# Expert results scattered by indirect stores to two rows per token, and combined once behind all passes

**Trace summary.** One profiled execution on the slowest core, in us unless ns is written; L12 is line 12 of the kernel. 1 busy time (PEld: TensorE's weight loads), 2 busy tenths in 40 slices (PEclk: granted clock), 3 DMA queues, 4 the chain that ended last, 5 costly groups with the idle time before them and its releaser, 6 DMA issues.

```text
span 2919.6 us, 38568 instructions
## 1 busy us (share of the span) xinstructions
PE 2739.3 (94%) x16323; PEld 2136.3 (73%) x16323; DVE 905.7 (31%) x1621; ACT 399.6 (14%) x773; POOL 282.6 (10%) x161
## 2 busy tenths in 40 slices
PE   7899999999999999999999988999989999989898
PEld 4466665589999999999998855555555655555787
DVE  2433334468866544544420020000000100000212
ACT  2211111212222000000010020000000000000312
POOL 0000000155556000200010000000000000000100
PEclk9999999999999999999999999999999999999999
DMA  5363444324333333333355159999999999999521
GB/s 144 119 180 93 145 140 125 100 84 123 114 104 116 116 116 116 116 116 116 116 163 216 58 203 423 428 425 425 425 427 420 423 424 426 422 428 407 205 82 44
DMA packets 224920, 647.59 MB, mean 222 GB/s; under 512 B 7804, under 2 KB 196756, under 8 KB 205908
## 3 DMA queue, kind: packets, MB, share of 16 engines
q1 hardware_dynamic: 209904, 598.89, 54.1%
q0 software_dynamic: 6528, 27.56, 3.0%
q10 hardware_dynamic: 8394, 19.79, 1.7%
HBM read 616.18 MB, written 30.04 MB: 221 GB/s over the span
## 4 chain that ended last, share of the span: by engine, by line
PE 83%; DMA 11%; DVE 2%; ACT 1%; issue 1%; SPq 0%; DVEq 0%; POOL 0%; ACTq 0%; POOLq 0%
PE bank L1572 29%; PE bank L1481 14%; DMA arena<-in_w_exp_down_dram 10%; PE bank L1746 9%; PE bank L1731 8%; PE bank L1710 6%; PE bank L1772 6%; PE bank L1670 6%; PE bank L1541 1%; DMA arena<-in_w_in_dram 1%; PE bank L1776 1%; PE bank L1546 0%; PE bank L1527 0%; DMA arena<-in_x_prompt_dram 0%; DVE arena L1302 0%
## 5 line engine op out<-in xcount | busy, mean ns | idle before, releaser
L1572 PEld LDWEIGHTS bank<-arena 128*128 128x128 f32 x5376 | 875.7, 190 | 9.0 <-issue 4.5
L1572 PE MATMUL bank<-arena 128*128 128x192 f32 x5376 | 878.4, 326 | 2.9 <-issue 2.3
L1731 PE MATMUL bank<-arena 128*64 128x256 f32 x4096 | 451.8, 380 | 24.2 <-DVE arena L1302 16.6
L1481 PE MATMUL bank<-arena 128*128 128x384 f32 x1280 | 420.0, 490 | 14.2 <-DMA arena<-in_w_in_dram 12.9
L1731 PEld LDWEIGHTS bank<-arena 128*64 128x64 f32 x4096 | 298.8, 137 | 177.0 <-issue 28.6
L1481 PEld LDWEIGHTS bank<-arena 128*128 128x128 f32 x1280 | 244.3, 192 | 187.7 <-DMA arena<-in_w_in_dram 13.5
L1746 PE MATMUL bank<-arena 128*64 128x512 f32 x1024 | 252.3, 650 | 54.3 <-DMA arena<-in_w_exp_down_dram 43.4
L1746 PEld LDWEIGHTS bank<-arena 128*64 128x64 f32 x1024 | 78.9, 149 | 207.2 <-issue 207.2
L576 POOL TENSOR_TENSOR arena<-arena 128x1024 f32<-128x1024 f32 x72 | 191.5, 2659 | 152.0 <-DMA arena<-in_w_in_dram 138.8
L1710 PEld LDWEIGHTS bank<-arena 128*128 128x128 f32 x1632 | 186.3, 194 | 17.1 <-issue 13.0
L1710 PE MATMUL bank<-arena 128*128 128x128 f32 x1632 | 189.5, 278 | 4.0 <-ACT arena L853 4.0
(11 more groups left out here) (341 smaller groups left out, 1609.1 us busy)
## 6 DMA issues: line engine op xcount, KB each, us to landing
arena<-in_w_exp_gate_dram SPq DMA_DIRECT2D x32, 4096.0 KB, 16.0
arena<-in_w_exp_up_dram SPq DMA_DIRECT2D x32, 4096.0 KB, 17.4
arena<-in_w_exp_down_dram SPq DMA_DIRECT2D x32, 4096.0 KB, 19.0
arena<-in_w_in_dram SPq DMA_DIRECT2D x48, 2048.0 KB, 8.3
arena<-in_w_out_m_dram SPq DMA_DIRECT2D x8, 2048.0 KB, 8.1
arena<-in_w_out_r_dram SPq DMA_DIRECT2D x8, 2048.0 KB, 8.3
arena<-in_w_o_dram SPq DMA_DIRECT2D x8, 2048.0 KB, 8.3
expert_rows<-arena ACTq DMA_DIRECT2D x64, 256.0 KB, 10.6
```

The source lines that it names most:

```text
L1481: last = mm(banks[(m + c) % 2][:, 0:T], w[:, k, c * 128:(c + 1) * 128], xnT[:, k, :], start=(k == 0), stop=(k == KC - 1))
L1572: last = mm(bank, stationary[:, k, :], moving[:, k, :], start=(k == 0), stop=(k == HK - 1))
L1731: last = mm(banks[2 * x + i][h * SLOTS:(h + 1) * SLOTS, 0:FF // 2], xe[:, k, x * SLOTS:(x + 1) * SLOTS], w[:, k, h * (FF // 2):(h + 1) * ( ...
```

**Starting point.**

| what | before |
|---|---|
| time, median of 3 (lowest to highest) | 2922.82 us (2916.18 to 2925.36) |
| profiled execution, its span | 2921.11 us, 2919.6 us |
| TensorE busy, share of the span | 2739.3 us, 94% |
| VectorE, ScalarE, GpSimd busy | 905.7, 399.6, 282.6 us |
| DMA in the slices from 1752 us to 2628 us | 9 tenths or more, 420 to 428 GB/s |
| DMA in the last four slices (from 2628 us) | 407, 205, 82, 44 GB/s |
| matmuls of the gate and up products (L1731) | 4096, 451.8 us busy |
| matmuls of the down products (L1746) | 1024, 252.3 us busy |

**Task.**

```python
def _hier_moe(x2, w_rg, b_rg, w_re, b_re, w_gate, w_up, w_down):   # x2: 384 x 2048, 32 experts, hidden size 512
    g_prob = softmax(x2 @ w_rg + b_rg)
    g_w, g_idx = lax.top_k(g_prob, 1)
    e_logit = take_along_axis((x2 @ w_re + b_re).reshape(T, 4, 8), g_idx[:, :, None], axis=1)[:, 0]
    e_w, e_local = lax.top_k(softmax(e_logit), 2)
    e_w = e_w / sum(e_w)
    weight, expert = g_w * e_w, g_idx * 8 + e_local
    ...
    def expert_block(args):
        rows, e = args
        xb = x2[rows]
        return (silu(xb @ w_gate[e]) * (xb @ w_up[e])) @ w_down[e]
    ...
    contrib = ys[dest] * weight[order][:, None]
    return zeros_like(x2).at[token].add(contrib)
```

**Change tried.** Each result row goes straight to the place of its token: the table is now indexed by 2 x token + (0 for the first choice, 1 for the second), in half rows of 4 KB. TensorE multiplies `pick` with a small matrix of row numbers (`pair_rows`), which leaves for each slot its row number, and 0 for an empty slot; VectorE adds a constant that puts an empty slot out of bounds. GpSimd issues one indirect store an expert, with a bounds check that drops rows out of bounds. The gathers, the slot numbers and the per-pass weights go away; once behind all passes SyncE loads the table in six plain loads, each half the columns of a tile with both rows of a token, and VectorE adds them. The order of a pass no longer has a wait on the combination, and the loads of `p_in` share the semaphore of the loads of `x_res`.

```diff
@@ SyncE
             with sp.Fori(1, n_pass * NE) as n:
-                sp.wait_ge(comb_done, (n // NE) * COMB + COMB + 1)
-                sp.sem_inc(wait_stop, 1)
                 load_expert(n % NE, n)
...
             load_ple(0, 1)
+            sp.wait_ge(yrow_free, n_pass * NE + 1)
+            sp.sem_inc(wait_stop, 1)
+            for t in range(NT):
+                for half in range(2):
+                    cols_of = slice(half * (D // 2), (half + 1) * (D // 2))
+                    sp.dma_start(cg[t][:, :, cols_of], y_d[256 * t:256 * t + 256, :].rearrange("(p k) d -> p k d", k=2)[:, :, cols_of]
+                                 ).then_inc(comb_in[2 * t + half], 16)
@@ GpSimd
             with pool.Fori(0, n_pass) as p:
-                for h in range(2):
-                    pool.wait_ge(yrow_out[h], p * (16 * NE) + 16 * NE + 1)
-                pool.wait_ge(e_step, p * (4 * NE) + 4 * NE + 4)
-                for n in range(2 * NT):
...
-                    pool.indirect_dma_start(out=cg[n], out_offset=None, in_=y_d[:, :],
-                                            in_offset=bass.IndirectOffsetOnAxis(ap=ridx_col(n % 2, n // 2), axis=0)).then_inc(comb_in[n], 16)
+                with pool.Fori(0, PAIRS) as q:
+                    for x in range(2):
+                        E = p * NE + 2 * q + x
+                        pool.wait_ge(rows_ready, p * PAIRS + q + 1)
+                        pool.wait_ge(dn_free, 2 * E + 4)
                         pool.sem_inc(wait_stop, 1)
+                        pool.indirect_dma_start(out=y_halves, out_offset=bass.IndirectOffsetOnAxis(ap=row_i[:, x:x + 1], axis=0),
+                                                in_=yrow.rearrange("p j c -> p (j c)"), in_offset=None,
+                                                bounds_check=4 * T - 1, oob_is_err=False).then_inc(yrow_out, 16)
+                        pool.wait_ge(yrow_out, 16 * E + 16)
+                        pool.sem_inc(yrow_free, 1)
@@ ScalarE
                             if j == 0:
-                                for h in range(2):
-                                    act.wait_ge(yrow_out[h], 16 * E + 1)
+                                act.wait_ge(yrow_free, E + 1)
                             A(yrow[:, j, :], banks[6 + j][:, :], ACT.Copy).then_inc(dn_free, 1)
-                        act.wait_ge(dn_free, 2 * E + 4)
-                        for h in range(2):
-                            act.dma_start(y_d[ds((2 * q + x) * SLOTS, SLOTS), :].rearrange("s (h j c) -> h s j c", j=2, h=2)[h],
-                                          yrow[h * SLOTS:(h + 1) * SLOTS, :, :]).then_inc(yrow_out[h], 16)
@@ VectorE
             def next_pick(q):
+                V.tensor_copy(pair_rows, row_of[:, :, ds(q * 2, 2)] if not isinstance(q, int) else row_of[:, :, 2 * q:2 * q + 2])
...
+            V.memset(half_col[0:64, :], float(ABSENT))
+            V.memset(half_col[64:128, :], float(ABSENT + 1))
+            link(STT(row_of, oh2, 2.0, spread(tok_row, NE), ALU.mult, ALU.add))
...
-            for k, oh in enumerate((oh1, oh2)):
-                link(TT(c1, oh, spread_mid(ie32, NT), ALU.mult))
...
-                xe_columns(0, 1 + k)
+            for b in range(1, 3):
+                xe_columns(0, b)
...
+            def pair_row_indices(n):
+                dve.wait_ge(rows_mm, n + 1)
+                dve.wait_ge(yrow_free, n * 2 + 1)
+                TS(row_i, banks[2][:, 256:260:3], half_col, None, ALU.add).then_inc(rows_ready, 1)
+            pair_row_indices(0)
...
                     for b in range(4):
                         xe_columns(p * PAIRS + q + 1, b)
+                    pair_row_indices(p * PAIRS + q + 1)
...
-                for n in range(2 * NT):
-                    k, t = n % 2, n // 2
-                    dve.wait_ge(comb_in[n], p * 16 + 16)
-                    for lo, hi in ((0, D),) if k == 0 else ((0, D // 2), (D // 2, D)):
-                        STT(x_res[:, t, lo:hi], cg[n][:, lo:hi], pweight[:, k, t:t + 1], x_res[:, t, lo:hi],
+            for t in range(NT):
+                for half in range(2):
+                    dve.wait_ge(comb_in[2 * t + half], 16)
+                    cols_of = slice(half * (D // 2), (half + 1) * (D // 2))
+                    for k in range(2):
+                        STT(x_res[:, t, cols_of], cg[t][:, k, cols_of], eweight[:, k, t:t + 1], x_res[:, t, cols_of],
                             ALU.mult, ALU.add).then_inc(comb_done, 1)
@@ TensorE, at the end of pick_tokens
                     last.then_inc(xe_tr, 1)
+                for x in range(2):
+                    for t in range(NT):
+                        for h in range(2):
+                            last = mm(banks[2][h * SLOTS:(h + 1) * SLOTS, 256 + 2 * x:258 + 2 * x], pick[:, t, x * SLOTS:(x + 1) * SLOTS],
+                                      pair_rows[:, t, :], start=(t == 0), stop=(t == NT - 1))
+                last.then_inc(rows_mm, 1)
```

More of the change, by code:

```diff
@@ L36 @@
 PAIRS = NE // 2
-COMB = 3 * NT
+COMB = 4 * NT
+ABSENT = 8192
 PLE = 256
@@ L263, in hybrid_stream_step @@
         ge = v3(rr.take(NT * EG), NT)
-        ie32 = rr.take(NE)
         ir32 = rr.take(NE)
@@ L269, in hybrid_stream_step @@
         npass_i = rr.take(2).bitcast(i32)
-        ridx = rr.take(2 * NT).bitcast(i32)
+        row_of = v3(rr.take(NT * NE), NT)
+        tok_row = rr.take(NT)
+        pair_rows = v3(rr.take(2 * NT), NT)
+        half_col = rr.take(1)
+        row_i = rr.take(2).bitcast(i32)
         eweight = v3(rr.take(2 * NT), 2)
-        pweight = v3(rr.take(2 * NT), 2)
         rx = Region(RY, 6144)
@@ L277, in hybrid_stream_step @@
         yrow = v3(rx.take(2 * 512), 2)
+        y_halves = y_d.rearrange("s (h c) -> (s h) c", h=2)
         rq = Region(keep.at, 6144)
@@ L299, in hybrid_stream_step @@
         f_sum, f_mean, f_root, f_rstd = (sm[:, 40 + 4 * i:40 + 4 * i + NT] for i in range(4))
-        cg = [slot[i][:, h * D:(h + 1) * D] for i in (0, 1, 5) for h in range(2)]
+        cg = [v3(slot[i], 2) for i in (0, 1, 5)]
         gffn_in = sem("gffn_in")
@@ L313, in hybrid_stream_step @@
         gu_act, h_mul, h_tr, gu_done = sem("gu_act"), sem("h_mul"), sem("h_tr"), sem("gu_done")
-        yrow_out = [sem("yrow_out0"), sem("yrow_out1")]
-        mch, dn_free, p_loaded, ple_step, f_rc = sem("mch"), sem("dn_free"), sem("p_loaded"), sem("ple_step"), sem("f_rc")
+        yrow_out, yrow_free, rows_mm, rows_ready = sem("yrow_out"), sem("yrow_free"), sem("rows_mm"), sem("rows_ready")
+        dn_free, ple_step, f_rc = sem("dn_free"), sem("ple_step"), sem("f_rc")
         comb_in, comb_done = [sem(f"comb_in{n}") for n in range(2 * NT)], sem("comb_done")
@@ L352, in end @@
                 self.base, self.k = self.start + trips * per, 0
-        def ridx_col(k, t):
-            return ridx[:, k * NT + t:k * NT + t + 1]
         def spread(ap, n):
@@ L482, in _ @@
             load_ple(0, 1)
+            sp.wait_ge(yrow_free, n_pass * NE + 1)
[5 more added lines that the diff above has]
+                                 ).then_inc(comb_in[2 * t + half], 16)
             for h in range(2):
-                sp.wait_ge(comb_done, n_pass * COMB + 1 + 3 * (h + 1))
-                sp.sem_inc(wait_stop, 1)
+                sp.wait_ge(comb_done, 4 * (h + 1))
                 load_ple(1, h)
-            sp.wait_ge(comb_done, n_pass * COMB + 1 + COMB)
-            sp.sem_inc(wait_stop, 1)
+            sp.wait_ge(comb_done, COMB)
             sp.dma_start(gfin, a["g_final"].partition_broadcast(128)).then_inc(gfin_in, 16)
@@ L614, in _ @@
                 src = a["p_prompt"][0, 0, t * 128:(t + 1) * 128, :] if t < 2 else a["p_sample"][0].rearrange("b s d -> (b s) d")
-                pool.dma_start(p_in[:, t, :], src).then_inc(p_loaded, 16)
+                pool.dma_start(p_in[:, t, :], src).then_inc(x_again, 16)
             pool.dma_start(w_r[:, :, 0:EG], a["w_router_group"][0].rearrange("(k p) c -> p k c", p=128)).then_inc(router_in, 16)
@@ L623, in _ @@
             pool.tensor_copy(ones_b, ones).then_inc(bf_ready, 1)
-            pool.iota(ie32, pattern=[[1, NE]], base=0, channel_multiplier=0, allow_small_or_imprecise_dtypes=True).then_inc(consts_ready, 1)
+            pool.iota(tok_row, pattern=[[512, NT]], base=-ABSENT, channel_multiplier=4, allow_small_or_imprecise_dtypes=True).then_inc(consts_ready, 1)
             pool.iota(ir32, pattern=[[-1, NE]], base=100, channel_multiplier=0, allow_small_or_imprecise_dtypes=True).then_inc(consts_ready, 1)
+            pool.sem_inc(yrow_free, 1)
             pool.wait_ge(pass_ready, 1)
@@ L629, in _ @@
             with pool.Fori(0, n_pass) as p:
-                for h in range(2):
-                    pool.wait_ge(yrow_out[h], p * (16 * NE) + 16 * NE + 1)
-                pool.wait_ge(e_step, p * (4 * NE) + 4 * NE + 4)
-                for n in range(2 * NT):
-                    if n == 0:
-                        pool.wait_ge(comb_done, p * COMB + COMB + 1)
-                        pool.sem_inc(wait_stop, 1)
```

(38 more changed lines are left out.)

**Forecast.** Transfers were taken to set the pace of the expert stage, with TensorE close behind. 2922.8 - 20 (skipped slots) - 2 (the end) = 2900.8 us, predicted as 2901 us, range 2891 to 2916 us.

**Outcome.** Change in run time: -0.45%.

| | before | after |
|---|---|---|
| time, median of 7 (lowest to highest) | 2920.89 us (2914.99 to 2925.36) | 2907.0 us (2902.84 to 2912.23) |
| ratio to the kernel before | 1 | 0.9955 (95% interval 0.9944 to 0.9966) |
| span of the profiled execution | 2919.6 us | 2907.7 us |
| 15 pairs, from the second gathering of tokens to the last | 925.17 us | 911.38 us |
| last gathering to the first `w_ple_gate` matmul | 25.11 us | 25.76 us |

The kernel is faster by 0.45%, 13.1 us by the ratio (13.9 us between the medians), where 22 us were forecast. In the one profiled execution of each kernel the 15 pairs became 13.8 us shorter. The end behind them did not become shorter.

A forecast was written before the change was run, and what follows sets the result against it.

The forecast's parts named there:

- The main cause: Expert stage: full DMA engines set the pace, TensorE close behind; traffic taken away comes back as time, about 20 us.
- 20 us, out of some 25 us of DMA time: Expert stage: storing only 768 live rows removes about 25 us of transfers, of which 20 us shortens the kernel.
- 5 us for a queue that runs dry: Expert stage: single-buffered weight areas sometimes leave the queue empty, so only 20 us of the 25 comes back.
- the 50.9 us of waits for weights: Expert stage: TensorE's waits, 43.4 us for down and 7.5 us for up matrices, the limit of the gain.
- what is added lies mostly off the path: Expert pairs: row-number matmuls, index operation and indirect stores mostly do not lengthen the loop; no cost in the sum.
- The reason given for the row-number matmuls: Each expert pair: twelve matmuls of two columns fall into TensorE's wait of about 1 us for the last column copy.
- a gain of 2 us at the end: Behind the last scatter: loads in halves, without GpSimd issues of 1 us each, replace the gathers and save 2 us.
- The slower case that was named: Expert loop: skipped slots cost like stored ones, late scatters add about 1 us in 16 pairs; 2939 us; slower 0.07.

**Why the prediction was right in sign and in its main cause, and where two of its terms missed.**

**The main cause, foreseen.** The forecast said that the DMA engines set the pace of the expert loop, and that most of what skipped slots free comes back as time. Skipped slots are the whole gain. With the empty slots stored too, the changed kernel took 2926.8 us instead of 2907.0 us, and the DMA share of its table stores went from 1.7% back to 4.1%. The old kernel with only 24 of its 64 rows stored took 2900.1 us instead of 2920.6 us. By the ratios that is 18.4 us and 17.8 us for 10.5 MB, give or take 4 and 6 us. The forecast had 20 us, out of some 25 us of DMA time.

**Why not all of the DMA time came back, foreseen in kind.** The forecast allowed 5 us for a queue that runs dry because weight areas have one buffer. The DMA share of the first 14 pairs fell from 1.00 to 0.99. The stores that went away took 1.5 us a pair of experts, and a pair became 1.0 us shorter; the rest, an estimate of 0.5 us a pair or some 8 us over 16 pairs, is idle. With a third of the matmuls that gather tokens taken out of both kernels, the engines stayed full and the change was worth 16.6 us instead of 13.1 us, a difference that the intervals do not settle. So that this idle time is what kept the gain small is likely and not shown. The picture of a loop that transfers alone set was too simple: that cut also shortened the old kernel's pair from 61.7 us to 60.7 us. Relief on either side, TensorE or transfers, was paid out only in part.

**The way the gain reached TensorE, not foreseen.** The forecast said that traffic taken away comes back until the 50.9 us of waits for weights are gone. In 15 pairs only 4.7 us of those waits went. The down matmuls took 228.3 us instead of 237.1 us, because TensorE stood at its lower clock for 30.7 us instead of 51.2 us. In the old kernel with 24 rows stored it was the other way round, 11.3 us of waits and 5.4 us of down matmuls. The size of the gain followed the bytes in both.

**The failed step: "what is added lies mostly off the path".** The forecast gave the new machinery (the matmuls of two columns that leave the row numbers, the index operation on VectorE, the indirect stores through GpSimd, the final loads) no cost. With the empty slots stored too, and so the same bytes as before, the new kernel was 0.18% slower than the old one, 5.3 us (2.6 to 8.2 us). The reason given for the row-number matmuls was right: put alone in the old kernel they left it at 2920.5 us beside 2920.3 us, since they stand in a wait of 1 us for a column copy. The index operation was also off the path: in the pair looked at (from 2193 us) it ran 2.7 us into a stretch of 14 us of gate and up matmuls. With a plain store put back in place of the indirect one the changed kernel took 2903.2 us; the difference of 3.8 us points to the indirect store, but its interval doesn't settle it. That run also stands level with the old kernel with 24 rows stored (ratios 0.9941 and 0.9939), which leaves nothing measurable for the rest of the machinery. Of the indirect store only 1.7 us, at the end, is seen in the trace. Where the other part of the 5.3 us lies stays open: in the profiled executions the new kernel with all slots stored took 3.0 us more in the 15 pairs than the old one and 1.2 us more at the end, but already 2.7 us more ahead of the experts, where the change hardly reaches.

**The second miss: a gain of 2 us at the end.** It measured as a loss of 0.65 us: from the last gathering to the first matmul of the next stage it took 25.76 us instead of 25.11 us. The forecast counted six issues of GpSimd saved, but not that the last store now goes through GpSimd itself. It is issued 0.85 us after the copy instead of 0.19 us. The reading back of the table began earlier (7.4 us after the copy instead of 8.3 us), but one 1024 KB load is not quicker to its first addition (7.3 us) than the gather was (5.7 us). The 0.65 us itself is within what such a stretch varies: with a third of the gathering matmuls cut from both kernels it was 24.16 us after the change and 24.83 us before. No pair of profiles shows the 2 us. The page "DMA: Bandwidth & Descriptors" of the Trainium skill, section Specifications, gives first-byte latencies of about 1 us for DMAs of GpSimd and 0.6 us for those of SyncE and ScalarE; the direction agrees with what a plain store showed here, where the loads behind it were issued 1.0 us sooner after the store's own issue.

**The sum.** Forecast: 20 + 2 = 22 us. Measured by the ratios: 18.4 - 5.3 = 13.1 us, six tenths of it. The slower case that was named, that skipped slots cost as much as stored ones, did not come: each still makes a packet (4608 for 32 stores in both variants), but the stores' share fell with the bytes.

**What to carry to other kernels.**

Where a loop keeps the DMA engines full, price every byte by the share of its queue; padding rows that nobody reads are then the cheapest thing to drop. A bounds check that skips them works. A plain store of fewer rows moved the same bytes here, but its 24 rows an expert were set without regard to how many were live, so it lost results. About seven tenths of the DMA time came back here (18.4 of some 25 us), with TensorE busy for 90% of the loop. Price the new issue path as well, above all its last use, where the next stage waits for it. To split such a change, restore the bytes under the new machinery and remove them under the old one: two runs that should agree, and here did within their intervals (18.4 us and 17.8 us).

**What the runs showed of the hardware that was not expected.**

**Behind short waits TensorE lost its clock.** In nearly every pair of the kernel before, TensorE waits about 2.8 us for the down matrix, and then its granted clock is low for 3.4 us. Around one such place in the kernel before, by stretch:

```profile
2252.00:2253.80 1.80, 0.00 (x0) 0.00 (x0) 0.00 (x0) 0.00 (x0) 0.00 (x0) 1.00 1.12 482
2254.90:2258.30 3.40, 3.40 (x11) 1.00 (x8) 0.00 (x0) 0.00 (x0) 0.00 (x0) 0.51 1.00 434
2258.40:2262.50 4.10, 4.10 (x20) 1.19 (x16) 0.00 (x0) 0.60 (x1) 0.00 (x0) 1.00 1.15 496
```

The clock of 0.51 is the level of 1.2 GHz, and the others are that of 2.4 GHz. In the same kernel a group of 32 down matmuls takes 8.78 us instead of 7.09 us:

```profile
2228.68 7.09 PE L1746 MATMUL bank<-arena 128*64 128x512 f32 x32 [0.69 <-DVE arena L1365]
...
2253.83 8.78 PE L1746 MATMUL bank<-arena 128*64 128x512 f32 x32 [2.65 <-DMA arena<-in_w_exp_down_dram]
```

With fewer bytes that wait is about 2.2 us, and the clock stays up more often: over the 15 pairs it was at its lower level for 51.2 us before and 30.7 us after, some 10 us of TensorE time at half the clock. It shows in TensorE's busy time, which stayed at 780.2 us over 14 pairs though the row matmuls added 12 us (14 x 0.87 us). That is not all gain: after the change, the three pairs that had no low stretch and came behind pairs that had one took 58.9 to 59.4 us, but the ones behind them 60.9 to 61.4 us, and two of those waited 1.9 and 2.2 us for the up matrix. What the clock gave in one pair was mostly taken back by a wait in the next.

**A skipped row is nearly free.** All 128 slots of a scatter pass through the queue, yet 32 scatters with 1536 live half rows took 1.7% of the engines' time against 4.1% with all 4096 stored. At the price of the live ones alone it would be 1.5% (4.1% x 1536 / 4096).

**One core alone moves 425 GB/s.** The page "HBM Reference" of the Trainium skill, section Specifications (TRN2), gives about 425 GB/s for a core that streams alone; the 425 GB/s of the loop before agree. With less TensorE work in between, the same loop showed 431 GB/s.
